# Both mixers' output stage by halves of the tokens, with a third split buffer and sums in column groups

**Trace summary.** How to read it: one execution, slowest core, us unless ns; L and a number is a source line. 1 busy time by engine, 2 the same in 40 slices (tenths; PEclk the granted TensorE clock), 3 DMA queues, 4 the chain that set the end, 5 groups by cost and what they waited for, 6 DMA issues and landing times.

```text
span 1780.7 us, 21467 instructions
## 1 busy us (share of the span) xinstructions
PE 1421.6 (80%) x9010; PEld 928.4 (52%) x9010; DVE 601.4 (34%) x988; ACT 428.1 (24%) x671; POOL 39.3 (2%) x47
## 2 busy tenths in 40 slices
PE   7999765575575799997655755758999999999997
PEld 6788221121121475672211211215999989899996
DVE  5555100000000247651000000002555566865556
ACT  3442100000000233430000000001343454654343
POOL 3000000000000002100000000000000000000000
PEclk9989888777787889998886887869999999999999
DMA  9726999999999952379999999999546665236560
GB/s 338 219 109 273 415 423 424 424 425 423 425 423 424 389 215 95 126 283 424 423 424 424 425 424 424 424 424 386 180 166 197 229 211 166 72 99 205 178 203 24
DMA packets 148836, 533.48 MB, mean 300 GB/s; under 512 B 9868, under 2 KB 73628, under 8 KB 100508
## 3 DMA queue, kind: packets, MB, share of 16 engines
q1 hardware_dynamic: 146148, 527.07, 75.5%
q10 hardware_dynamic: 1176, 2.18, 0.8%
q0 software_dynamic: 1440, 3.18, 0.6%
HBM read 529.78 MB, written 2.62 MB: 299 GB/s over the span
## 4 chain that ended last, share of the span: by engine, by line
PE 52%; DMA 36%; DVE 5%; SPq 4%; ACT 2%; issue 1%; DVEq 0%; ACTq 0%
PE bank L1668 14%; PE bank L613 11%; DMA arena<-in_moe_w_up 9%; DMA moe_slots<-in_moe_w_up 9%; DMA xT<-in_moe_w_down 8%; PE bank L1684 7%; PE bank L1114 5%; DMA moe_slots<-in_moe_w_down 3%; DMA xT<-in_moe_w_up 3%; DMA ring<-in_moe_w_down 3%; PE bank L497 3%; PE bank L1154 3%; PE bank L314 2%; SPq L1308 2%; SPq L1300 1%; DMA ring<-in_moe_w_up 1%
## 5 line engine op out<-in xcount | busy, mean ns | idle before, releaser
L568 DVE TENSOR_TENSOR w_lo<-ring,w_hi 128x1024 fp32r<-128x1024 f32 x200 | 244.4, 1224 | 239.7 <-ACT w_hi L563 232.4
L1114 PE MATMUL bank<-ring,arena 128*32 128x512 f32 x1016 | 217.8, 738 | 99.4 <-DMA ring<-in_moe_w_up 47.9
L563 ACT ACTIVATE w_hi<-ring 128x1024 fp32r<-128x1024 f32 x200 | 211.2, 1058 | 315.9 <-PE bank L1668 151.2
L1668 PE MATMUL bank<-xT_hi,w_hi 128*128 128x256 f32 x704 | 199.8, 284 | 0.6 <-DVE xT_lo L460 0.4
L1668 PE MATMUL bank<-xT_hi,w_lo 128*128 128x256 f32 x704 | 199.2, 283 | 0.0
L1668 PE MATMUL bank<-xT_lo,w_hi 128*128 128x256 f32 x704 | 199.2, 283 | 0.0
L1154 PE MATMUL bank<-ring,arena 128*32 128x512 f32 x536 | 133.9, 815 | 79.0 <-DMA moe_slots<-in_moe_w_down 25.1
L1273 DVE TENSOR_TENSOR arena<-arena,bank 64x512 f32<-64x512 f32 x32 | 22.1, 690 | 433.1 <-ACT arena L1209 433.1
L1114 PEld LDWEIGHTS bank<-ring,arena 128*32 128x32 f32 x1016 | 46.2, 122 | 217.8 <-issue 215.7
L1668 PEld LDWEIGHTS bank<-xT_hi,w_hi 128*128 128x128 f32 x704 | 135.1, 192 | 1.6 <-issue 0.9
L1668 PEld LDWEIGHTS bank<-xT_lo,w_hi 128*128 128x128 f32 x704 | 135.1, 192 | 0.7
(11 more groups left out here) (286 smaller groups left out, 2313.9 us busy)
## 6 DMA issues: line engine op xcount, KB each, us to landing
ring<-in_moe_w_gate SPq DMA_DIRECT2D x76, 1024.0 KB, 26.5
ring<-in_moe_w_down SPq DMA_DIRECT2D x65, 1024.0 KB, 27.0
ring<-in_moe_w_up SPq DMA_DIRECT2D x51, 1024.0 KB, 26.8
arena<-in_moe_w_up SPq DMA_DIRECT2D x28, 1024.0 KB, 26.8
arena<-in_moe_w_gate SPq DMA_DIRECT2D x28, 1024.0 KB, 26.5
moe_slots<-in_moe_w_up SPq DMA_DIRECT2D x24, 1024.0 KB, 26.8
moe_slots<-in_moe_w_gate SPq DMA_DIRECT2D x24, 1024.0 KB, 26.6
moe_slots<-in_moe_w_down SPq DMA_DIRECT2D x24, 1024.0 KB, 27.1
```

What stands on the lines that cost most here:

```text
L563: nc.scalar.activation(dst, raw, ACT.Copy).then_inc(hi_ready, 1)
L568: nc.vector.tensor_tensor(lo, raw, hi.bitcast(F32), ALU.subtract).then_inc(split_ready, 1)
L1114: last = nc.tensor.matmul(ps[B_GU[j % 2]][32 * c:32 * c + 32, :], xin[:, k, j * CAP:(j + 1) * CAP], w, start=(k == 0), stop=(k == KD - 1), ...
L1668: last = nc.tensor.matmul(ps[2 * s + f][:, n * SEQ:(n + 1) * SEQ], w_parts[wp][:, buf, k * P:(k + 1) * P], (xT_hi3, xT_lo3)[xp][:, k, :], ...
```

**Old kernel.**

| | before |
|---|---|
| median of three runs | 1781.36 us (1778.82 to 1783.51) |
| profiled execution | 1783.23 us, span 1780.7 us |
| TensorE matmul busy | 1421.6 us (80%) |
| VectorE, ScalarE busy | 601.4 us (34%), 428.1 us (24%) |
| mean rate of the DMA engines | 300 GB/s (424 GB/s within the expert stages) |
| chain that ended last | PE 52%, DMA 36%, DVE 5%, SyncE's queue 4%, ACT 2% |

**Computes.**

```python
# layer 0: mlstm mixer, layer 1: gla mixer, each followed by a mixture of experts
x = layer_norm(ALPHA * x + mixer(x));  x = layer_norm(ALPHA * x + ec_moe(x))
# mlstm:  z = x @ w_in;  q, k, v, o, gates = split(z)
#   per head and direction:  s = (q k^T) * weights;  den = sum(s);  h = (s v) / max(|den|, exp(-m))
#   out = (sigmoid(o) * head_norm(h_fwd + h_bwd)) @ w_out
# gla:    out = (silu(r) * head_norm(o_fwd + o_bwd)) @ w_out
# ec_moe: 16 experts, each takes its 32 best tokens; three 1024 x 1024 weights per expert
# layer 2: pooling over windows, layer 3: differential attention, each followed by
#   silu(x @ w_gate) * (x @ w_up) @ w_down   with 2816 features
```

**Modification.** The products of the two mixers use three split buffers, the third over `h_slot` (slot 10), which is no longer a general slot and opens to the expert stage with the split slots. The first chunk runs its three products as three passes over `k`. The denominators are summed by matmuls with `ones` as the stationary operand in four column groups, then turned by four small ones, between the output gate's chunks. Each mixer's z is made, transposed, split and multiplied tile by tile, the residuals are issued around the transposes, and the last two chunks go tile by tile; so do the pool's products and the attention's last chunks. The layer norms behind these four stages finish tile 0 before they wait for tile 1. At the start the gates' weights go over ScalarE's queue, and part of the constants and GpSimd's loads are issued later. `rows` is `xhat` of that layer norm; `more` holds back a chunk's count until its second tile.

```diff
-GENERAL, ARENA_SLOTS, SPLIT_SLOTS, XT_SLOT = tuple(range(11)), tuple(range(11, 15)), tuple(range(15, 19)), 19
+GENERAL, ARENA_SLOTS, SPLIT_SLOTS, XT_SLOT = tuple(range(10)), tuple(range(11, 15)), (10, *range(15, 19)), 19
...
+            heads = lambda at: [(0, 0, acc_done, at + 1), (0, 1, acc_done, at + 1), (1, 0, chunk_done, att_mix.done(30)),
+                                (1, 1, chunk_done, att_mix.done(31))]
...
+            pool = lambda at: [(0, 0, acc_done, at + 1), (0, 1, acc_done, at + 2), (1, 0, acc_done, at + 3),
...
+        TILE_FIRST = (0, 2, 4, 6)
+
+        def xhat(dve, n, i):
+            dve.wait_ge(rstd_ready, NT * n + i + 1)
+            nc.vector.tensor_scalar(y3[:, i, HALF:D], acc(i, 1), rstd[:, i:i + 1], nmr[:, i:i + 1],
+                                    ALU.mult, ALU.add).then_inc(xhat_vec, 1)
...
+                if at == 3 and n in TILE_FIRST:
+                    inverse_std(0)
+                    rows(0)
                 dve.wait_ge(done, count)
-                if at == 3:
+                if at == 3 and n not in TILE_FIRST:
...
-            if gen:
+            if gen and gen - 1 not in TILE_FIRST:
                 keep_clock(0, 10)
             bank = 4 if gen == 4 else 0
             if not gen:
                 pe.wait_ge(ident_in, 16)
+                keep_clock(0, 6)
             for i in range(NT):
                 if not gen:
+                    if i:
+                        keep_clock(0, 4, P)
                     pe.wait_ge(x_in[i], 16)
+                elif i and gen - 1 in TILE_FIRST:
+                    keep_clock(0, 7, P)
...
         zT_psum, zT_act = sem("zT_psum"), sem("zT_act")
-
-        def transpose_z(pe, m):
-            pe.wait_ge(z_ready, NT * (m + 1))
+        Z_BANKS = (((2, 3), (0, 1)), ((0, 1), (2, 3)))
+
+        def transpose_z(pe, m, i):
+
+            pe.wait_ge(z_ready[i], m + 1)
             for k in range(KD):
-                for i in range(NT):
-                    last = nc.tensor.transpose(ps[k // 2][:, (k % 2) * SEQ + i * P:(k % 2) * SEQ + (i + 1) * P],
-                                               y3[:, i, k * P:(k + 1) * P], ident)
+                last = nc.tensor.transpose(ps[Z_BANKS[m][i][k // 4]][:, k % 4 * P:(k % 4 + 1) * P],
+                                           y3[:, i, k * P:(k + 1) * P], ident)
+                if k % 4 == 3:
+                    last.then_inc(zT_psum, 1)
+
+        def zT_scalar(act, m, i, zT, col):
+
+            for k in range(KD):
+                act.wait_ge(zT_psum, 4 * m + 2 * i + k // 4 + 1)
+                ins = nc.scalar.activation(zT[:, k, i * P:(i + 1) * P],
+                                           ps[Z_BANKS[m][i][k // 4]][:, k % 4 * P:(k % 4 + 1) * P], ACT.Copy, scale=col(k))
                 if k % 2:
-                    last.then_inc(zT_psum, 1)
-
-
-        def zT_scalar(act, m, zT, col):
-            for k in range(KD):
-                act.wait_ge(zT_psum, KD // 2 * m + k // 2 + 1)
-                nc.scalar.activation(zT[:, k, :], ps[k // 2][:, k % 2 * SEQ:(k % 2 + 1) * SEQ], ACT.Copy,
-                                     scale=col(k)).then_inc(zT_act, 1)
-
-        def zT_vector(dve, m, zT):
-            split_T(dve, "z", m, zT, zT_act, KD * m)
-
-
+                    ins.then_inc(zT_act, 1)
+
+        def zT_vector(dve, m, i, zT):
+
+            n, t = split_before("z", m), slice(i * P, (i + 1) * P)
+            for b in range(4):
+                c, at = slice(2 * b, 2 * b + 2), 4 * i + b + 1
+                dve.wait_ge(zT_act, KD * m + at)
+                nc.vector.tensor_copy(xT_hi3[:, c, t], zT[:, c, t]).then_inc(xhi_vec, 1)
+                dve.wait_ge(xhi_vec, n + at)
+                nc.vector.tensor_tensor(xT_lo3[:, c, t], zT[:, c, t], xT_hi3[:, c, t].bitcast(F32),
+                                        ALU.subtract).then_inc(xlo_ready, 1)
...
-                return c % 2
+                return c % 3
 
             def free(self, c):
 
-                return self.at + c - 1
+                return self.at + (c - 1 if c < 2 else max(c - 2, 0))
...
+            def first_chunk(self, pe, operand):
+
+                for p, (wp, xp) in enumerate(((0, 0), (0, 1), (1, 0))):
+                    pe.wait_ge(*((hi_ready, self.at + 1) if wp == 0 else (split_ready, self.at + 1)))
+                    for k in range(KD):
+                        if wp == 0 and k % 2 == 0:
+                            pe.wait_ge((xhi_vec, xlo_ready)[xp], split_before(*operand) + k // 2 + 1)
+                        last = nc.tensor.matmul(ps[0][:, 0:SEQ], split_buffer(wp, 0)[:, k * P:(k + 1) * P],
+                                                (xT_hi3, xT_lo3)[xp][:, k, :], start=(p == k == 0),
+                                                stop=(p == 2 and k == KD - 1))
+                last.then_inc(chunk_done, 1)
+
+            def products(self, pe, c, todo, operand, more=False):
...
+            def output(self, pe, m, c0):
+
+                self.token_chunk(pe, c0, (4, 6), ("z", m), True, (0,))
+                transpose_z(pe, m, 1)
+                self.token_chunk(pe, c0 + 1, (4, 6), ("z", m), True, (0,))
+                for c in (c0, c0 + 1):
+                    self.token_chunk(pe, c, (4, 6), ("z", m), True, (1,))
+                for c in (c0 + 2, c0 + 3):
+                    self.token_chunk(pe, c, (4, 6), ("z", m), True)
+                for c in (c0 + 4, c0 + 5):
+                    self.token_chunk(pe, c, (5, 7), None, True)
+                for i in range(NT):
+                    for c in (c0 + 6, c0 + 7):
+                        self.token_chunk(pe, c, (5, 7), None, True, (i,))
 
...
-        AV_BANK = {(i, h): (h if i == 0 else (5, 6, 7, 0)[h]) for i in range(NT) for h in range(4)}
+        AV_BANK = {(i, h): ((6, 7, 2, 3), (0, 1, 6, 7))[i][h] for i in range(NT) for h in range(4)}
...
-            for c in range(8):
-                ml_mix.feature_chunk(pe, c, c // 2, None if c else ("x", 0))
+            ml_mix.first_chunk(pe, ("x", 0))
+            for c in range(1, 8):
+                ml_mix.feature_chunk(pe, c, c // 2)
...
+            pe.wait_ge(w_ready, 4)
+            for d, (c, t0, n), start in ((0, (0, 0, 256), True), (0, (256, 128, 128), False),
+                                         (1, (128, 0, 256), True), (1, (0, 0, 128), False)):
+                for h in range(4):
+                    last = nc.tensor.matmul(ps[4][32 * h:32 * h + 32, d * SEQ + t0:d * SEQ + t0 + n], ones[:, 0:32],
+                                            ml_A[:, h, d, c:c + n], start=start, stop=not start, tile_position=(0, 32 * h))
+            last.then_inc(sums_psum, 1)
             pe.wait_ge(v_ready, 4)
-            ml_mix.token_block(pe, 5, (0, 1))
-            pe.wait_ge(w_ready, 4)
+            for c in (20, 21):
+                ml_mix.token_chunk(pe, c, (0, 1))
+            pe.wait_ge(sums_ready, 1)
+            for i in range(NT):
+                for d in range(2):
+                    at = i * 8 + d * 4
+                    last = nc.tensor.matmul(ps[5][:, at:at + 4], sum_rows[:, d * SEQ + i * P:d * SEQ + (i + 1) * P],
+                                            ident[:, 0:P:32], start=True, stop=True)
+            last.then_inc(den_psum, 1)
+            for c in (22, 23):
+                ml_mix.token_chunk(pe, c, (0, 1))
 
             blocks = {(0, 0): [(0, 0)], (0, 1): [(0, 128), (1, 256)], (1, 0): [(0, 0), (1, 128)], (1, 1): [(1, 256)]}
             for i in range(NT):
                 for h in range(4):
-                    for d in range(2):
-                        todo = blocks[d, i]
-                        for n, (s, c) in enumerate(todo):
-                            last = nc.tensor.matmul(ps[4][:, i * 8 + h * 2 + d:i * 8 + h * 2 + d + 1],
-                                                    ml_A[:, h, d, c:c + P], ones[:, 0:1],
-                                                    start=(n == 0), stop=(n == len(todo) - 1))
-            last.then_inc(den_psum, 1)
-            pe.wait_ge(o_ready, 4)
-            for i in range(NT):
-                for h in range(4):
-                    if i == 1 and h == 3:
-                        pe.wait_ge(h_done, 1)
+                    if h == 2 and i == 0:
+                        pe.wait_ge(o_ready, 2)
+                    elif h == 0 and i == 1:
+                        pe.wait_ge(o_ready, 4)
+                    elif h >= 2:
+                        pe.wait_ge(h_done, h - 1)
                     for d in range(2):
                         todo = blocks[d, i]
                         for n, (s, c) in enumerate(todo):
@@ -762,16 +845,18 @@
                                                     ml_A[:, h, d, c:c + P], ml_v[:, s, h * DV:(h + 1) * DV],
                                                     start=(n == 0), stop=(n == len(todo) - 1))
                     last.then_inc(num_psum, 1)
+            pe.wait_ge(den_ready, 1)
+            residual(pe, 0)
+            transpose_z(pe, 0, 0)
```

(122 more changed lines are left out.)

143 lines of the change are left out of this document (73 added, 70 removed).

**Predicted.** TensorE was taken to set the mixers' pace and DMA the expert stages' rate. Gains on the chain of waits summed to 21.5 us, less 1.5 for smaller instructions: 20 us, so 1761 us, range 1751 to 1772 us.

**After the run.**

| | before | changed |
|---|---|---|
| median | 1781.58 us (4 runs, 1778.82 to 1783.51) | 1752.65 us (4 runs, 1752.24 to 1753.55) |
| span of the profiled execution | 1780.7 us | 1751.2 us |
| TensorE matmul busy | 1421.6 us | 1408.3 us |
| VectorE, ScalarE busy | 601.4 us, 428.1 us | 600.0 us, 430.7 us |

The account below looks back on a forecast made before the run.

Parts of the forecast that it names:

- The third split buffer: Both mixers' products: it can win at most 3.3 us of w_lo waits in the first, about 1.5 in GLA; 3 taken.
- The sums in column groups: mLSTM denominators: 48 one-column matmuls take 7.6 us, the new ones in four column groups an estimated 2.5; 5 us go.
- z, the mixer's gated result, by halves of the tokens: Mixer ends: tile 0's z made, transposed and split while tile 1 is finished, residuals in gaps; about 3.5 us each.
- The start: First chunk, starting at 17.61 us: by separate passes and a lighter queue it should end 2.5 us earlier.
- The norms: Four layer norms behind the stages: with tile 0 done before, each should win 1 us, so 4.
- The expert stages hand the gain on: Expert stages, at the DMA's rate: a mixer ending earlier frees slots earlier, so its gain should pass through.
- the lost general slot is free: Ahead of the experts: the lost slot should cost nothing, as its 1 MB lands in DMA slack (engines 0.43 busy).
- 1.5 us off for smaller instructions: ScalarE and VectorE: 1.5 us deducted from the summed gains for smaller instructions.

**Why the prediction was right in direction and too small in size.**

The forecast was 1761 us, a gain of 20 us summed from six terms, with 1751 to 1772 as its range; measured were 1752.65 us and 28.9 us of gain, 1.65 us inside the range's fast end. That the range held owes something to luck, as one term was several times too small, one effect was missing, and the terms that were too high made up for a part of that only.

The main cause of the gain is that TensorE no longer loses time at the first mixer's sums and at both mixers' chunks and output products. Two parts are the largest. With two split buffers and the output products of both token tiles together, instead of tile by tile, put back, the kernel took 1769.19 us, 16.5 us more. The kernel before did not pay all of that: with both put back, the stretches from the numerators to the last output product took 45.2 us in mLSTM and 41.1 us in GLA, where before they took 43.0 (45.7 less 2.7 for the numerators' low clock) and 37.8, so some 5.5 us belong to the undone orders as they run in the changed kernel (probably to the smaller copies, which stay), and about 11 of the 28.9 us are left. With the one-column matmuls that summed the denominators alone put back it took 1759.85 us, 7.2 us more; by stages the sums and the clock behind them won 8.1 us (5.4 and 2.7).

- **The third split buffer, priced at 3 us for both mixers: mis-sized, and the step that failed most.** It was bounded by TensorE's waits for w_lo, the low part of the split weights: 3.3 us in the first mixer and about 1.5 us in GLA. With two buffers put back alone, the kernel took 1763.41 us: 10.8 us more. Its trace has 4.1 us of that in the chunks of the two mixers and 5.5 us in their output stages. The bound came from the old order of the work, where the output stage never waited for a buffer, and the change made a new use for the third: while tile 0 is multiplied ahead of tile 1, two chunks are open at once. With the order undivided as well, the buffers' share was 7.6 us (1769.19 less 1761.57), each of these prices being good to 2 or 3 us. The waits for w_lo were also not what the buffer removes in GLA: its wait of 1.3 us there stands in the kernel before and in the changed one, while the wait of the first scores for the copy of k is 3.1 us with two buffers and 0.8 us with three.
- **The sums in column groups, priced at 5 us by their own time: right on that, and a term was missing.** The sums went from 7.59 to 2.23 us, 5.4 us. The numerators behind them were left out of the forecast's sum: the first half took 7.93 us, most of it at a clock of 0.50, and takes 5.25 at 1.00. With the one-column sums put back it took 7.36 us again and the whole kernel 7.2 us more; with 64 columns in place of one the clock stayed at 1.00, the half took 5.31 us, and the kernel 1756.93 us.
- **z, the mixer's gated result, by halves of the tokens, priced at 3.5 us for each mixer: close in mLSTM, too much in GLA.** From the first numerators to the last output product mLSTM won 6.5 us, of which 2.7 us are the numerators' clock and 3.9 us are left for this. Of these, 1.7 us are again clock, as before the change it fell to 0.50 behind a stop of 2.2 us for the last heads. GLA won 2.2 us. The forecast called its 11.9 us there "the same stretch" as the 23.5 us in mLSTM, but it counted them from the end of the first half of the numerators and not from their start. TensorE's order alone put back cost 8.9 us (1761.57 us), more than the forecast 7: a 3.4 us wait in each mixer was followed by half clock, in mLSTM to about 120 us. That kernel is slower from numerators to last product than the kernel before was (44.3 us against 43.0 without the sums' clock, 39.5 against 37.8 in GLA), probably since it keeps the smaller copies that the halves need; so its price is not what the old order cost before.
- **The start, priced at 2.5 us: right in size.** The first split product came at 15.06 us instead of 17.61. With the masks, the order of VectorE's copies and the large constants put back, the kernel took 1755.04 us, 2.4 us more, hardly clear of its uncertainty; in its trace 1.9 us are lost by the first split product, and 1.4 us of these by the identity's later landing (3.53 us instead of 2.10). So the lighter queue is shown; what the three separate passes of the first chunk give was not tried alone.
- **The norms, priced at 4 us for four: too much.** From the last output product to the end of the transposes it was 4.16 us before and is 3.64 us after, in each mixer (154.98 to 159.14 and 133.90 to 137.54 in the first): 0.5 us each. The pool's whole stage won 1.0 us and the attention's 0.8, which holds their products by tile too. With the mixers that is 2.8 us.
- **The expert stages hand the gain on, and the lost general slot is free: right.** The shift ahead of them and at their ends agrees within 0.2 us.
- **1.5 us off for smaller instructions: not seen as a loss.** VectorE and ScalarE together are busy 1.2 us longer than before (601.4 to 600.0, 428.1 to 430.7), and the stages in which they are won all the same.

By stages, without the sums and their clock, the chunks of the two mixers up to the numerators won 6.6 and 2.6 us, 9.2 in all, where only the 3 us of the buffer were forecast.

Not every stop costs clock. With two buffers TensorE waited three times for w_lo in the first mixer, 1.1 us at the longest, and the clock stayed at 1.00 throughout; behind the 2.0 and 2.2 us waits of before and the 3.4 us wait of the undivided order it fell to 0.50. In GLA one and the same place shows both. The products of the first level behind the scores waited 2.3 us in the changed kernel and ran mostly at half clock, and waited 2.6 us in the kernel with 64-column sums and ran at full clock, 3.65 us against 2.02 for the same 16 records. The first three rows are of the changed kernel (wait, chain, window), the others of the one with 64 columns:

```profile
PE bank L1472 <- DVE arena L1586: 2.3, 1, 2.3
649.37 3.65 PE bank L1472 x16
650.00:652.00 2.00, 2.00 (x12) 2.00 (x11) 1.67 (x3) 1.35 (x2) 0.36 (x1) 0.50 0.03 8
...
PE bank L1463 <- DVE arena L1577: 2.6, 1, 2.6
652.18 2.02 PE bank L1463 x16
652.00:654.00 2.00, 1.82 (x16) 1.85 (x17) 2.00 (x5) 0.68 (x1) 0.00 (x0) 1.00 0.00 0
```

The low stretch of the kernel before at 66 us has hardly a stop ahead of it (0.26 us). It lies behind eight records of matmuls whose operands fill 4 of the 128 rows (L724, 2.0 us from 63.39 us), and so does the one at 60 us in the kernel with the undivided order; in the six other traces the clock stayed at 1.00 there. The window of the kernel before, and those eight records (L794) in the chain of the undivided order:

```profile
66.00:68.00 2.00, 2.00 (x8) 1.58 (x7) 2.00 (x8) 0.79 (x1) 0.00 (x0) 0.68 0.47 54
...
57.21 1.92 PE bank L794 x8
```

What decides in such cases stays open. So does the share of the clock in the 6.6 us that the first mixer's chunks up to the numerators won: about 3.3 us of them are half-clock stretches of before that are gone after (at 32 to 36 and 66 to 70 us), but no run brought exactly these back. The buffer alone brought back 2.0 us there and the old order of VectorE's copies 1.1.

The Trainium skill, page "TensorE: Matmul & The Clock Gate", section "Part 1: The HAM clock gate", says that the array's clock is set by how busy the engine has lately been, with two states, and gives idleness as what brings the lower one. The levels agree with this case's windows, 0.50 and 1.00 with mixed windows between. An idle gap fits the low clock behind the 3.4 us wait; for the sums the measurement goes further, as it fell with the engine busy for 2.00 of 2.00 us, on streams of one column. The Trainium skill's page "TensorEngine Tiling (Array Packing)", section "Performance Considerations", states that a matmul with one free column takes as long as one with 60. This case's trace agrees: 20 records in 2 us with one column and 21 with 64, both at clock 1.00. In both, TensorE's weight loads were busy for 2.00 of 2.00 us too, so that the loads may be what sets this pace.

**What to carry to other kernels.**

Price a one-column or otherwise thin run of matmuls (few columns streamed for each weight load) together with what follows it: the row to read is the granted clock behind it, not the busy share. Splitting a stage by halves and adding a buffer are one change, since each half holds its buffers longer; a wait bound read from the old order does not bound a new one. Where the next stage is bound by DMA, look for slack ahead of it first, as here, where the DMA engines were busy 0.43 of the time and the whole shift of 22 us went through.

**What the runs showed that was not expected.**

- A busy TensorE can lose its clock: 48 one-column records took it from 1.00 to 0.50 within 4 us, in the kernel before and again when they were put back, and 64 columns per matmul did not. The router's 32 records of 16 columns did it in every trace.
- The same instructions and waits can meet different clocks: at 60 to 62 us the clock was 0.50 in one profiled execution and 1.00 in another, 1.6 us apart over 96 records of products, and GLA's chunks took 126.2 to 128.6 us in the five kernels traced that have three buffers and differ only outside them. One profile's span is therefore no better than 2 us or so for a small term.
- Column groups run side by side, by this estimate: 32 records of 128 or 256 columns took 1.44 us. At the numerators' pace (24 records of 256 columns in 5.25 us) the same columns, 192 on average, would take 32/24 x 192/256 x 5.25 = 5.25 us, so the four groups gave a factor of 3.6.
